# Own-column projections in plain fp32, a new order of units, and late w_ada products that add in one PSUM bank

### Which function is being tuned?

```python
mod = (jax.nn.silu(c) @ w_ada[l] + b_ada[l])[:, None, :]
sh_m, sc_m, g_m, sh_f, sc_f, g_f = jnp.split(mod, 6, axis=-1)
h = rmsnorm(x, norm_mix_w[l]) * (1.0 + sc_m) + sh_m
...
z, xbc, dt, q, k, v = jnp.split(h @ w_in, SPLITS, axis=-1)
xbc, new_conv = causal_dwconv(xbc, conv_hist, conv_w, conv_b)
...
x = x + g_m * mix
h = rmsnorm(x, norm_ffn_w[l]) * (1.0 + sc_f) + sh_f
...
x = x + g_f * f
```

### Which lines change?

- C, Z and Q units are no longer split: they are multiplied as loaded, in plain fp32, with a plain copy of the own columns of h (HOWN), which VectorE makes between the convolutions of XB units 1 and 2. The ring of hi/lo tiles serves only the units that are still split.
- K units stand at 8, 11, 14 and 17, with Z and Q units between them; the scan's tiles are placed anew, and its decay tiles lie in the part of xb_T that is read no more.
- The late w_ada is loaded in 32 pieces of 512 KB into three buffers. Each piece is four products of 256 columns, after the group of columns that LATE_AFTER names. All add into one bank: the stationary input is a window of a wider tile of zeros that puts each chunk's two rows at their own place. One copy and one sum (16 columns) replace eight.

```diff
-U_XB, U_C, U_K, U_Z, U_Q, U_V, U_OUT, U_UP, U_DOWN = 0, 6, 8, 12, 16, 20, 28, 36, 80
+U_XB, U_C, U_V, U_OUT, U_UP, U_DOWN = 0, 6, 20, 28, 36, 80
+U_K, U_Z, U_Q = (8, 11, 14, 17), (9, 10, 12, 13), (15, 16, 18, 19)
+SPLIT = [*range(U_XB, U_C), *U_K, *range(U_V, U_OUT)]
...
-    LA = [Region(RV + i * 8192, REND)(f"w_ada_late{i}", [P, 4, 512]) for i in range(2)]
+    SEGI, SEGE = XBC[:, 0:2, 0:4 * P], XBC[:, 2:4, 0:4 * P]
+    HOWN = r("h_own", [P, KT, FC])
+    LA = [r(f"w_ada_late{i}", [P, 4, 256]) for i in range(3)]
...
-        LATE_BEHIND = [4, 5, 6, 7, 8, 10, 11, 12]
-        LATE_AFTER = {2: 4, 3: 5, 4: 6, 5: 7, 7: 8, 8: 9, 9: 10, 10: 11, 11: 12}
-        SSD_STATE_AT = {3 + j: j for j in range(7)}
+        LATE_BEHIND = [5] * 5 + [6] * 2 + [7] * 3 + [8] * 9 + [9] + [10] + [11] * 3 + [14] * 3 + [15] + [17] * 4
+        LATE_AFTER = [8, 9, 10, 11, 11, 12, 13, 13, 14, 15, 15, 16, 17, 18, 19, 20,
+                      20, 21, 22, 22, 25, 26, 27, 28, 30, 31, 32, 32, 33, 35, 35, 36]
+        SSD_STATE_AT = {23 + j: j for j in range(7)}
...
             def late_in(i):
-                if i < 2:
-                    sp.wait_ge(sem("dt_product"), 1)
+                if i < 3:
+                    sp.wait_ge(sem("own_copied"), 3)
                 else:
-                    sp.wait_ge(sem("ada_used"), 4 + i - 1)
+                    sp.wait_ge(sem("ada_used"), ADA_FIRST + i - 2)
...
+            def late_products(i):
+                c, h, e = i // 4, i // 2 % 2, i % 2
+                pe.wait_ge(sem(f"ada_in{i % 3}"), 16 * (i // 3 + 2))
+                for j in range(4):
+                    mm = pe.matmul(PS[32 * j:32 * j + 32, 6, 256 * e:256 * (e + 1)],
+                                   CT[:, 4 * h + j, COND0 - 2 * c:COND0 - 2 * c + 32], LA[i % 3][:, j, :],
+                                   start=(i == 0), stop=(i == LATE[-1]))
+                mark(mm, "ada_used")
...
                 for k in range(KT):
-                    mm = chunk(PS[:, BANK[q], 0:c1 - c0], n, k, HH[:, k, c0:c1], HL[:, k, c0:c1], k == 0, k == KT - 1)
+                    if n in SPLIT_AT:
+                        mm = chunk(PS[:, BANK[q], 0:c1 - c0], n, k, HH[:, k, c0:c1], HL[:, k, c0:c1], k == 0, k == KT - 1)
+                    else:
+                        mm = chunk32(PS[:, BANK[q], 0:c1 - c0], n, k, HOWN[:, k, c0 - C0:c1 - C0], k == 0, k == KT - 1)
...
-            z, qs = ([Q_OF[u + n][0] for n in range(4)] for u in (U_Z, U_Q))
-            proj(z[0])
-            tile_in(0)
...
+            for n in range(U_K[0], U_V):
+                for q in Q_OF[n]:
+                    proj(q)
+                    if q - 1 in SSD_STATE_AT:
+                        prev_state(SSD_STATE_AT[q - 1])
+                    if q in SSD_STATE_AT:
+                        prev_tile(SSD_STATE_AT[q])
+                    if q == Q_OF[U_K[2]][1]:
+                        tile_in(0)
+                    if n == U_Q[1]:
+                        tile_out(0)
+                    if q == Q_OF[U_K[3]][1]:
+                        tile_turn(0)
+                    late_after(q)
+                    if q == Q_OF[U_K[3]][2]:
+                        tile_in(1)
+                        late_sum()
...
+            def own_copy():
+                ve.wait_ge(sem("dt_product"), 1)
+                for k0, k1 in ((4, 5), (0, 4), (5, 8)):
+                    step(ve, ve.tensor_copy(HOWN[:, k0:k1, :], XT[:, k0:k1, C0:T]), "own_copied")
             for c in range(6):
+                if c == 2:
+                    own_copy()
...
                         ac.wait_ge(sem("dt_product"), 1)
+                        ac.wait_ge(sem("own_copied"), 2)
                         mark(ac.activation(DTR[:, :].rearrange("p (g n) -> p g n", g=3), PS[:, 3:6, 0:TG], ACT.Copy), "dt_rows")
```

More of the change, by code:

```diff
@@ L51 @@
 NCHUNK = 12
-U_XB, U_C, U_K, U_Z, U_Q, U_V, U_OUT, U_UP, U_DOWN = 0, 6, 8, 12, 16, 20, 28, 36, 80
+U_XB, U_C, U_V, U_OUT, U_UP, U_DOWN = 0, 6, 20, 28, 36, 80
+U_K, U_Z, U_Q = (8, 11, 14, 17), (9, 10, 12, 13), (15, 16, 18, 19)
 NU = 102
 RING = 3
+SPLIT = [*range(U_XB, U_C), *U_K, *range(U_V, U_OUT)]
+SPLIT_AT = {n: i for i, n in enumerate(SPLIT)}
 COLS = {}
@@ L70 @@
 ADA_SEQ = [(s, h) for s in range(2, 6) for h in range(2)]
+NLATE = len(ADA_SEQ)
+COND0 = 2 * (NLATE - 1)
 def constants():
@@ L319, in build @@
                 group(U_XB + n, "xb", n, g * TG, (g + 1) * TG, 3 * n + g if n < 2 else g)
+        small = 0
         for n in range(2):
             group(U_C + n, "c", n, C0, T, n)
[L322 to L328, removed]
+        for n in range(U_K[0], U_V):
+            if n in U_K:
+                for g in range(3):
+                    group(n, "k", U_K.index(n), g * TG, (g + 1) * TG, small % 2)
+                    small += 1
+            else:
+                kind, i = ("z", U_Z.index(n)) if n in U_Z else ("q", U_Q.index(n))
+                group(n, kind, i, F0, T, small % 2)
+                small += 1
         V_PASS = [[0, 4, 1, 2, 3], [8, 5, 6, 7]]
@@ L362, in w_slot @@
         def w_slot(n):
-            return WHs[n % RING], WLs[n % RING]
+            return WHs[SPLIT_AT[n] % RING], WLs[SPLIT_AT[n] % RING]
         def weights_ready(e, n):
-            if n < U_OUT:
-                e.wait_ge(sem("w_lo"), n + 1)
+            if n in SPLIT_AT:
+                e.wait_ge(sem("w_lo"), SPLIT_AT[n] + 1)
             else:
                 e.wait_ge(sem(raw_sem(n)[0]), raw_sem(n)[1])
-        LATE = list(range(4, NCHUNK))
-        LATE_BEHIND = [4, 5, 6, 7, 8, 10, 11, 12]
-        LATE_AFTER = {2: 4, 3: 5, 4: 6, 5: 7, 7: 8, 8: 9, 9: 10, 10: 11, 11: 12}
-        SSD_STATE_AT = {3 + j: j for j in range(7)}
+        LATE = range(4 * NLATE)
+        LATE_BEHIND = [5] * 5 + [6] * 2 + [7] * 3 + [8] * 9 + [9] + [10] + [11] * 3 + [14] * 3 + [15] + [17] * 4
+        LATE_AFTER = [8, 9, 10, 11, 11, 12, 13, 13, 14, 15, 15, 16, 17, 18, 19, 20,
+                      20, 21, 22, 22, 25, 26, 27, 28, 30, 31, 32, 32, 33, 35, 35, 36]
+        SSD_STATE_AT = {23 + j: j for j in range(7)}
         def mod_chunk(c):
             bias = V("b_ada").rearrange("p (s k) -> p s k", s=6)
[L380 to L384, removed]
+            ss, ks = slice(0, 2), slice(2 * c, 2 * c + 2)
             n = (ss.stop - ss.start, ks.stop - ks.start)
@@ L410, in unit_in @@
                 if RING <= n < U_OUT:
-                    weights_ready(sp, n - RING)
+                    if n - RING in SPLIT_AT:
+                        weights_ready(sp, n - RING)
+                    else:
+                        sp.wait_ge(*unit_used(n - RING))
                 elif n >= U_OUT + NF:
@@ L423, in late_in @@
             def late_in(i):
-                if i < 2:
-                    sp.wait_ge(sem("dt_product"), 1)
-                else:
-                    sp.wait_ge(sem("ada_used"), 4 + i - 1)
-                c, h = LATE[i // 2], i % 2
-                sp.dma_start(LA[h][:, :, :], a["w_ada"][c, :, 4 * h:4 * h + 4, :]).then_inc(sem(f"late_in{h}"), 16)
+                if i < 3:
+                    sp.wait_ge(sem("own_copied"), 3)
+                else:
+                    sp.wait_ge(sem("ada_used"), ADA_FIRST + i - 2)
+                piece = a["w_ada"][ADA_FIRST + i // 4].rearrange("p k n -> p (k n)")[:, i % 4 * 1024:(i % 4 + 1) * 1024]
+                sp.dma_start(LA[i % 3][:, :, :], piece.rearrange("p (k n) -> p k n", k=4)).then_inc(sem(f"ada_in{i % 3}"), 16)
             sp.dma_start(CIN[:, :, :], a["c_t"]).then_inc(sem("cond_in"), 16)
@@ L458, in _ @@
                 unit_in(n)
-                if n in LATE_BEHIND:
-                    late_in(2 * LATE_BEHIND.index(n))
-                    late_in(2 * LATE_BEHIND.index(n) + 1)
+                for i in LATE:
+                    if LATE_BEHIND[i] == n:
+                        late_in(i)
                 if n == U_V + 6:
@@ L519, in _, with ada_products, late_after, late_sum @@
                 mark(mm, "sq_used")
-            def ada_products(c, ks, w):
-                for k in ks:
+            def ada_products(c, w):
+                for k in range(KT):
                     g = 32 * (k % 4)
-                    mm = pe.matmul(PS[g:g + 32, 6, :], CT[:, k, :], w[:, k - ks[0], :], start=(k < 4), stop=(k >= 4))
+                    mm = pe.matmul(PS[g:g + 32, 6, :], CT[:, k, COND0:COND0 + 32], w[:, k, :], start=(k < 4), stop=(k >= 4))
                 mark(mm, "ada_used")
+            def late_products(i):
[6 more added lines that the diff above has]
+                mark(mm, "ada_used")
+            def late_after(q):
+                for i in LATE:
+                    if LATE_AFTER[i] == q:
+                        late_products(i)
+            def late_sum():
+                pe.wait_ge(sem("ada_row"), ADA_FIRST + 1)
+                for k in range(4):
+                    at = 2 * NLATE * k
+                    mm = pe.matmul(PS[:, 7, at:at + 2 * NLATE], MR[:, 0, k * P:(k + 1) * P], C("cond_sum"),
+                                   start=True, stop=True)
```

(98 more changed lines are left out.)

49 lines of the change are left out of this document (12 added, 37 removed).

### What did one profiled run look like?

The page is one execution under the profiler, slowest core; times in us unless marked ns, Lnnn a source line. Parts: engine busy times, 40 slices in busy tenths (PEclk is TensorE's granted clock), DMA queues, the critical chain, the costliest instruction groups (busy, mean ns, idle before and its releaser), DMA issues.

```text
span 538.0 us, 9148 instructions; the slowest of 8 cores (523.3 to 538.0 us)
## 1 busy us (share of the span) xinstructions
PE 488.0 (91%) x3265; PEld 428.8 (80%) x3265; DVE 225.2 (42%) x466; ACT 174.8 (32%) x454; POOL 83.0 (15%) x51
## 2 busy tenths in 40 slices
PE   0649989999999999999999998888799999999993
PEld 0326778788789888989988865588799999999992
DVE  1356549656542111122320158643446565661111
ACT  2464473252222111170512314543133434430001
POOL 0040033112220111165454310000000000000000
PEclk9977999999759999996999999999989999999997
DMA  7999104744255534114233230846997778884001
GB/s 214 327 326 321 45 2 149 243 188 171 70 199 196 197 111 163 40 47 149 80 118 122 67 117 2 284 175 200 324 326 253 258 256 263 253 258 164 2 1 45
DMA packets 23116, 90.49 MB, mean 168 GB/s; under 512 B 2972, under 2 KB 6000, under 8 KB 19744
## 3 DMA queue, kind: packets, MB, share of 16 engines
q1 hardware_dynamic: 22592, 88.66, 49.4%
q0 software_dynamic: 480, 1.24, 0.6%
HBM read 88.05 MB, written 1.85 MB: 167 GB/s over the span
## 4 chain that ended last, share of the span: by engine, by line
PE 81%; DMA 5%; ACT 5%; DVE 4%; issue 3%; SPq 1%; DVEq 0%; ACTq 0%
PE PS L510 28%; PE PS L504 8%; PE PS L505 8%; PE PS L506 8%; DMA x_T<-x_t 3%; PE PS L524 3%; PE PS L767 3%; PE PS L769 3%; PE PS L768 3%; PE PS L534 2%; PE PS L498 2%; PE PS L804 2%; DMA w_ada_late<-w_ada 2%; PE PS L823 1%; PE PS L662 1%
## 5 line engine op out<-in xcount | busy, mean ns | idle before, releaser
L504 PE MATMUL PS<-h_hi,weights_hi 128*128 128x348 f32 (+2 forms) x320 | 106.4, 332 | 3.7 <-DVE h_lo L1034 2.7
L505 PE MATMUL PS<-h_lo,weights_hi 128*128 128x348 f32 (+2 forms) x320 | 103.1, 322 | 0.0
L506 PE MATMUL PS<-h_hi,weights_lo 128*128 128x348 f32 (+2 forms) x320 | 102.8, 321 | 0.0
L1625 POOL TENSOR_TENSOR weights_lo<-weights_raw,weights_hi 128x1024 fp32r<-128x1024 f32 x28 | 69.5, 2487 | 188.7 <-ACT weights_hi L1372 188.7
L510 PE MATMUL PS<-ffn_in,tail_weights 128*128 128x150 f32 x704 | 93.4, 296 | 2.4 <-DVE ffn_in L1315 2.4
L510 PEld LDWEIGHTS PS<-ffn_in,tail_weights 128*128 128x128 f32 x704 | 92.9, 194 | 2.9 <-issue 2.9
L504 PEld LDWEIGHTS PS<-h_hi,weights_hi 128*128 128x128 f32 x320 | 64.2, 201 | 17.9 <-issue 17.8
L505 PEld LDWEIGHTS PS<-h_lo,weights_hi 128*128 128x128 f32 x320 | 64.4, 201 | 0.5 <-issue 0.5
L506 PEld LDWEIGHTS PS<-h_hi,weights_lo 128*128 128x128 f32 x320 | 64.3, 201 | 0.0
L510 PE MATMUL PS<-g_T,tail_weights 128*128 128x148 f32 x352 | 45.4, 289 | 0.0
L510 PEld LDWEIGHTS PS<-g_T,tail_weights 128*128 128x128 f32 x352 | 44.7, 190 | 0.0
(11 more groups left out here) (262 smaller groups left out, 658.9 us busy)
## 6 DMA issues: line engine op xcount, KB each, us to landing
tail_weights<-weights SPq DMA_DIRECT2D x74, 512.0 KB, 5.0
w_ada_late<-w_ada SPq DMA_DIRECT2D x16, 1024.0 KB, 6.8
weights_raw<-weights SPq DMA_DIRECT2D x28, 512.0 KB, 7.8
w_ada<-w_ada SPq DMA_DIRECT2D x4, 2048.0 KB, 27.3
x_T<-x_t SPq DMA_DIRECT2D x4, 1044.0 KB, 13.6
k_cache_T<-k_cache_t SPq DMA_DIRECT2D x1, 1024.0 KB, 6.8
v_cache_rows<-v_cache SPq DMA_DIRECT2D x1, 1024.0 KB, 10.3
x_own_T<-x_t SPq DMA_DIRECT2D x1, 600.0 KB, 13.4
```

Of the source, the lines that this page charges most:

```text
L504: pe.matmul(out, wh[:, ws], hi, start=start, stop=False)
L505: pe.matmul(out, wh[:, ws], lo, start=False, stop=False)
L506: return pe.matmul(out, wl[:, ws], hi, start=False, stop=stop)
L1625: mark(gp.tensor_tensor(wl[:, :], raw_slot(n)[:, :], wh[:, :].bitcast(F32), ALU.subtract), "w_lo")
```

### What were the times without the change?

| what | before |
|---|---|
| time, median of 3 | 538.12 us |
| profiled execution: its own time, and span of its slowest core | 539.57 us, 538.0 us |
| TensorE busy, share of the span | 488.0 us, 91% |
| VectorE, ScalarE, GpSimd busy | 42%, 32%, 15% |
| mean granted TensorE clock, that core | 0.946 |
| first late w_ada products begin | 96.75 us, after 1.1 us of waiting for their transfer |
| late w_ada: issue to landing, median of 16 halves | 6.8 us |
| weights: issue to landing, median of 28 units | 7.8 us |
| TensorE idle between 157.2 and 227.7 us | none |
| split of a unit: ScalarE, GpSimd, each | 1.05 us, 2.49 us |

### Did it help?

The edit saved 1.2% of the run time.

The changed kernel takes 529.35 and 530.28 us in two executions, where the kernel before has 536.89 us (median of five, 533.89 to 538.55). The ratio is 0.988, with a 95% interval from 0.983 to 0.993: about 6 to 7 us faster, where 16.6 were forecast.

A forecast was written before the change was run, and what follows sets the result against it. The prediction took TensorE to bound the kernel from the first late w_ada products to the end of V. It summed -6 -6 -7 -3 +4.5 +2 as about -16 to -17 us, giving 521.5 us, range 514 to 530.

The forecast's parts named there:

- Seven row sums go, 6 us: On TensorE, seven of the eight row sums of 0.79 us after the late w_ada products go: about 6 us saved.
- Plain fp32 takes 2.04 us a unit instead of 2.66, 6 us for ten units: Own-column units on TensorE: plain form 2.04 us each, taken from the tail, against 2.66 split; ten units give 6 us.
- 7 us of half clock around the C units and 3 around Z come back: Slow-clock stretches: most of the loss at the two C units returns, 7 us, and about 3 us around Z.
- The late products stay, about 15 us, since the columns are the same: Late w_ada products on TensorE: 32 quarters at half width equal eight chunks at 1.85 us, about 15 us, unchanged.
- The first quarter lands near 101 us, 4.5 us of new wait, and 2 us for weights requested behind quarters: First quarter loads after VectorE's own-column copy; TensorE, ready at 95.6, waits 4.5 us; first K, Z, Q units cost 2 us.
- The strongest way to the other side, 32 quarters and several units waiting 0.8 us each: Three buffers not refilled in time, clock staying at half: 30 us of waits eat the gain of 12, near 548 us.

### Why was the prediction wrong in size?

The direction held (faster), but the change gained 6 to 7 us (ratio 0.988, 0.983 to 0.993) where 16.6 were forecast, and the times of 529.35 and 530.28 us lie at or past the end of the range that reached to 530. One us of the difference is an error of adding: the forecast's own terms, -6 -6 -7 -3 +4.5 +2, give 15.5 us and 522.6, not 16.6 and 521.5.

The change acts in the stretch from the last dt product (near 86 us) to the first bias turn (near 290 us), and there the mean of the eight cores got 7.4 us shorter. Taking out work paid 18.0 us, where 22 were forecast, and 10.6 us came back in TensorE's own queue, where 6.5 were charged. That return is the main cause of the small gain, and the runs isolate two ways in which it arises. The first quarter of w_ada (one of the 32 pieces of 512 KB) waits for a copy that stands behind a convolution: with the copy moved ahead of that convolution and nothing else the ratio is 0.972 instead of 0.988. And the 32 quarters stand in 25 places, each of which interrupts full-width products: with the same products in 4 places (29 of 32 transfers left out in both kernels compared) it fell from 0.970 to 0.955.

Against the forecast's own terms 8.1 us are missing on the mean core. Of these, 5.8 are late and unchanged products that were forecast to cost nothing more, which is mainly the price of the places; 4.6 are clock and own columns, forecast at 16 and measured at 11.4; 1.7 us less idle time than charged and 0.6 more from the sums stand against them. The wait was in the forecast, with 4.5 us where taking it away brought 6.2; the price of the places was not in it at all.

- *Seven row sums go, 6 us.* Right: sums took 7.4 us and take 0.8.
- *Plain fp32 takes 2.04 us a unit instead of 2.66, 6 us for ten units.* Right in kind: a unit takes 2.09 us behind another and 2.24 to 2.30 behind a quarter of w_ada. With the quarters in 4 places the ten units took 20.5 us, 2.05 each, so the rate taken from the long stream of the tail was right and the excess belongs to the places. Together with the clock below the own columns fell from 30.8 to 21.7 us.
- *7 us of half clock around the C units and 3 around Z come back.* They did, as far as they were there, and from 150 to 290 us every core now has the full clock. The part around Z was there: all eight cores of the kernel before had 7 to 10 us at half clock between 230 and 252 us, worth 3 to 5. But the 7 us were read from one core, and this term failed in size. In the kernel before, over the 20 us around the C units, core 1 (the slowest, and the one that the page shows), core 5 and core 7 had

```profile
142.00:162.00 20.00, 20.00 (x96) 14.33 (x95) 12.69 (x21) 4.24 (x6) 7.50 (x3) 0.51 0.46 158
```

```profile
142.00:162.00 20.00, 20.00 (x152) 18.57 (x148) 14.31 (x30) 5.48 (x9) 5.76 (x3) 1.00 0.81 290
```

```profile
142.00:162.00 20.00, 18.75 (x151) 15.57 (x150) 13.44 (x22) 6.79 (x10) 6.81 (x3) 1.00 0.69 254
```

  a granted clock of 0.51, 1.00 and 1.00; the others 0.91, 0.91, 0.98, 0.91 and 0.57. The missing clock of all eight is 0.15 of 20 us on the mean, 3 us of work, not 7. Own columns and scan tiles together fell by 11.4 us on the mean core where own columns and clock were to bring 16. On core 1 against the slowest core after, the same groups with the sums fell by 22.9 us, near the 22 forecast (own columns 35.0 to 21.7, sums 8.3 to 0.8, scan tiles 15.3 to 13.2). But the slowest core does not draw the long slow stretch in every execution: core 1 had a mean granted clock of 0.946, and in eleven other executions of the kernel before the slowest core had 0.946 to 0.963, in seven of them above 0.95. The profiled execution (539.57 us) was also slower than the median (536.89).
- *The late products stay, about 15 us, since the columns are the same.* This is the step that failed outright, a cost put at nothing. They took 17.7 us, and the unchanged 348-column products went from 89.8 to 93.1 us, states and transposes from 12.0 to 13.2. The columns are the same, but the forecast left out what entering and leaving 32-column products costs: a quarter (eight records) alone took 0.57 us, two together 1.00, eight 3.59, and the product behind a place 0.36 us instead of 0.16. Of the 3.3 us on the 348-column products the half clock behind the first wait is about 1.1; they lost that much when the copy was moved ahead. With the 32 quarters in 4 places instead of 25 the stretch from the dt products to the bias turns is 7.5 us shorter. The Trainium skill, "TensorEngine Tiling (Array Packing)", section Key Properties, says that changing the tiling mode drains TensorE. The traces agree: the late products are 128x32 tiles between 128x128 ones, and both ends of a place are slow, while a change between fp32 and fp32r at full width delays nothing (0.16 us for the first product behind it). Here 21 places cost 7.5 us, 0.36 each, 0.3 us of the 7.5 being idle time.
- *The first quarter lands near 101 us, 4.5 us of new wait, and 2 us for weights requested behind quarters.* The landing was right (the products begin at 101.27 us on the slowest core). The moment from which TensorE waits was not. The table of the kernel before and the forecast take the products at 96.75 us for the first late ones and TensorE as ready at 95.6; but those are the second half's:

```profile
94.61 1.06 PE L524 MATMUL PS<-w_ada_late,cond_silu_T 128*32 128x512 f32 x8
96.75 1.06 PE L524 MATMUL PS<-w_ada_late,cond_silu_T 128*32 128x512 f32 x8 [1.08 <-DMA w_ada_late<-w_ada]
```

  The first half's began at 94.61 us without a wait, and in the changed kernel TensorE was ready at 93.7, so the wait was 7.5 us on that core and 6.2 on the mean core. The other waits of the changed kernel, behind the load of K unit 11, are 1.3 us on the mean core. As the kernel before had 2.6 us of idle time in the stretch and the changed one 7.4, the new idle time was 4.8 us on the mean core, 7.3 from the slowest to the slowest, where 6.5 were charged. Left out was that the clock follows: TensorE was idle for 7.5 us, the granted clock fell to 0.50 and stayed there for 5.7 us of work behind it. With the wait filled by useless products the clock stayed at 1.00, but the time was not to be told from the change (0.986, 0.984 to 0.989): this part is worth 1 to 2 us. Moving the copy away took out 6.2 us of the stretch, wait and clock together. A later request for the first late halves, put alone into the kernel before, made it 0.9% slower (0.65 to 1.24%): such a wait is mostly not made up later.
- *The strongest way to the other side, 32 quarters and several units waiting 0.8 us each.* It did not come. With the copy ahead of the convolution, leaving out 29 of the 32 transfers moved the ratio from 0.972 to 0.970, within the error of both, and took 3.1 us out of the stretch on the mean core: three buffers refilled behind the products are nearly enough.

The Trainium skill, "TensorE: Matmul & The Clock Gate", section Part 1, says that the throttled state is the default, that activity releases it, and names waits for DMA as one thing that brings it back. The traces agree: the clock fell in the wait and, with the wait filled, did not. What stays open is why two cores of the kernel before kept the half clock for 17 and 20 us around the C units and the others for 3 us or not at all, with the same instructions. In the changed kernel no core shows it, but that the short products taken away there were its reason is not shown: the kernel before with only the first late request moved back still has all of them, and in its profiled execution no core had more than 3.4 us of half clock around the C units.

### What carries over to other kernels?

Count how often TensorE goes from full-width tiles to 32-column ones and back, not only the columns: work cut into pieces to hide transfers pays at both ends of every place, so put as many pieces in one place as the buffers allow. When a load's buffer lies in space that another engine must first copy away, look at what stands ahead of that copy in the engine's own order: moving 1.6 us of copying ahead of 7 us of convolution took 6.2 us out of a stretch that the change itself had made 7.4 us shorter. And size what the clock gives back by all cores, not by the slowest one of one profile.

### What did the runs show of the hardware?

- Idle time on TensorE costs twice, but not twice its length: on the slowest core of the changed kernel 7.5 us of idle time brought 10.2 us at half clock, 4.6 of them within the idle time.
- Going from 128x128 tiles to 128x32 ones and back costs about 0.12 us at the start and 0.20 us behind, at full clock; going from plain fp32 to fp32r at full width costs nothing that the trace shows.
- Plain fp32 at 150 columns (2.09 us for a unit of eight products) is faster than the three fp32r products that replace one (2.66 us), at full clock.
- Ten plain fp32 products of 348 columns put into that wait kept the clock at full over it and brought no measurable time.
